# Down projection of a convolutional feed-forward block as one level of Strassen's product

### What is the reference?

```python
h2 = rms_norm(x, norm2_g)
up = depthwise_conv_seq(h2 @ w_up, conv_w, conv_b)
val, gate = jnp.split(up, 2, axis=-1)
x = x + (jax.nn.silu(gate) * val) @ w_down      # (2048 x 2816) @ (2816 x 1024)
...
return rms_norm(x, final_g)
```

### Which lines change?

The down projection becomes one level of Strassen's product: seven products in place of eight. The token, row and column dimensions are each cut in two: `th` (1024 tokens), `kh` (11 rows of 128 channels) and `ch` (512 columns). Each of the seven `PRODUCTS` names one or two pieces of the activations and the operation between them, one or two pieces of the weights and theirs, and the quadrants of the accumulator `y` that it is added to or subtracted from. A step `q` is one of 7 x 11 rows: up to two 512 KB pieces of `hidden` and up to two 256 KB pieces of `w_down` are loaded into two buffers of each kind (`araw`, `braw`), added in place by VectorE, and split into head and tail. TensorE uses a step for eight token tiles, one bank each; at the end of a product VectorE adds each bank to one or two parts of `y`, which now holds all 16 tiles (64 KB per partition), preloaded with the residual. `st`, `again`, `h2c`, `h1` and others share their space with the new buffers. The repair of the edge column between the two token halves moves into two writes to DRAM.

```diff
@@ -1526,25 +1526,27 @@
     with ExitStack() as ctx:
         m = Pool(nc, ctx, "ff")
         w = m.sb("w", [P, RING, 2, BLK], F32R)
-        with ExitStack() as first:
-            wraw = Pool(nc, first, "ff").sb("wraw", [P, 2, PER, BLK])
-        again = m.sb("again", [P, PER, 2, BLK], F32R)
         param = m.sb("param", [P, 64, 4])
         edge = m.sb("edge", [P, 4, 64])
         edge_p, edge_c, edge_n, fix = (edge[:, i, 0:n] for i, n in enumerate((UP, UP, UP, FK)))
         c = m.sb("c", [P, 2, 2, HT])
         vg = m.sb("vg", [P, 2, HT])
         val, gate = vg[:, 0], vg[:, 1]
-        st = m.sb("st", [P, 8, BLK])
-        fs = m.sb("fs", [P, KH, BLK])
-        h2c = m.sb("h2c", [P, 3, KH, 2, BLK], F32R)
-        with ExitStack() as first:
-            h1 = Pool(nc, first, "ff").sb("h1", [P, KH, 4, 2, BLK], F32R)
-        hid = m.sb("hid", [P, 2, 2, 2, BLK], F32R)
-        kraw = m.sb("kraw", [P, 2, BLK])
+        with ExitStack() as up:
+            u = Pool(nc, up, "ff")
+            st = u.sb("st", [P, 8, BLK])
+            fs = u.sb("fs", [P, KH, BLK])
+            with ExitStack() as first:
+                wraw = Pool(nc, first, "ff").sb("wraw", [P, 2, PER, BLK])
+            again = u.sb("again", [P, PER, 2, BLK], F32R)
+            h2c = u.sb("h2c", [P, 3, KH, 2, BLK], F32R)
+            h1 = u.sb("h1", [P, KH, 4, 2, BLK], F32R)
+        araw = m.sb("araw", [P, RA, 2, HT])
+        braw = m.sb("braw", [P, RB, 2, BLK])
+        hid = m.sb("hid", [P, SA, 2, HT], F32R)
+        y = m.sb("y", [P, NTOK, D])
         gain = m.sb("gain", [P, D])
         square = m.sb("square", [P, D], BF16)
-        y = m.sb("y", [P, YS, D])
         sumsq, mean, root, rstd, corr, scale = (
             m.sb(s, [P, NTOK]) for s in ("sumsq", "mean", "root", "rstd", "corr", "scale"))
         ps = m.banks()
...
@@ -1628,6 +1625,49 @@
             at_least(engine, tail_pool, sum(done))
             at_least(engine, tail_dve, len(done) - sum(done))
 
+        KD2 = FK // 2
+        PRODUCTS = (
+            (((0, 0),), None, ((0, 1), (1, 1)), ALU.subtract, ((0, 1, ALU.add), (1, 1, ALU.add))),
+            (((0, 0), (0, 1)), ALU.add, ((1, 1),), None, ((0, 1, ALU.add), (0, 0, ALU.subtract))),
+            (((0, 1), (1, 1)), ALU.subtract, ((1, 0), (1, 1)), ALU.add, ((0, 0, ALU.add),)),
+            (((1, 1),), None, ((1, 0), (0, 0)), ALU.subtract, ((0, 0, ALU.add), (1, 0, ALU.add))),
+            (((0, 0), (1, 1)), ALU.add, ((0, 0), (1, 1)), ALU.add, ((0, 0, ALU.add), (1, 1, ALU.add))),
+            (((1, 0), (1, 1)), ALU.add, ((0, 0),), None, ((1, 0, ALU.add), (1, 1, ALU.subtract))),
+            (((1, 0), (0, 0)), ALU.subtract, ((0, 0), (0, 1)), ALU.add, ((1, 1, ALU.add),)),
+        )
+        ENDS = len(PRODUCTS) - 1
+        NQ = len(PRODUCTS) * KD2
+
+        def pieces(q, side):
+            return PRODUCTS[q // KD2][2 * side]
+
+        def landed(q, side):
+
+            return 48 * PASSES + 16 * sum(len(pieces(i, side)) for i in range(q % 2, q + 1, 2))
+
+        def sums_to(q, side):
+
+            return sum(len(pieces(i, side)) == 2 for i in range(q + 1))
+
+        def tile_bank(i):
+            return (PER * LAST + 7 + i) % BANKS
+
+        def steps_done(q):
+
+            p, k = divmod(q, KD2)
+            first = 9 + 8 * (p - 1) if p else 0
+            if p == 0:
+                return k + 1
+            return first + max(k, 1)
+
+        def wait_step(engine, q):
+
+            p, k = divmod(q, KD2)
+            if k >= KD2 - 2:
+                engine.wait_ge(bank_done, TH * (p + 1))
+            else:
+                engine.wait_ge(step_used, steps_done(q))
+
         block = ctx.enter_context(nc.Block())
 
...
+            def load_raw(q):
+                p, k = divmod(q, KD2)
+                if q >= 2:
+                    sp.wait_ge(a_tail, q - 1)
+                    sp.wait_ge(w_tail, MADE + q - 1)
+                if k == 0 and p == 1:
+                    sp.wait_ge(fix_stored, 32)
+                if k == 0 and p == 2:
                     for s in range(2):
                         sp.wait_ge(hid_stored[s], 16 * FK)
-                at_least(sp, k_tail, n)
-                rows = hid_d[2 * pair * P:(2 * pair + 2) * P, b * BLK:(b + 1) * BLK]
-                sp.dma_start(kraw[:, :, :], rows.rearrange("(q p) t -> p q t", p=P)).then_inc(k_in, 16)
-
-            def load_y(b):
-                at_least(sp, y_in, 16 * TPB * b)
-                if b >= 2:
-                    sp.wait_ge(stored, 16 * TPB * (b - 1))
-                for n in range(b * TPB, (b + 1) * TPB):
-                    sp.dma_start(y[:, n % YS], x2[n * P:(n + 1) * P, :]).then_inc(y_in, 16)
+                for n, (th, kh) in enumerate(pieces(q, 0)):
+                    r = (KD2 * kh + k) * P
+                    sp.dma_start(araw[:, q % RA, n], hid_d[r:r + P, th * HT:(th + 1) * HT]).then_inc(raw_in[q % RA], 16)
+                for n, (kh, ch) in enumerate(pieces(q, 1)):
+                    r = KD2 * kh + k
+                    src = w_down[ch * PAIRS + r // 2][:, r % 2 * HALF:(r % 2 + 1) * HALF]
+                    sp.dma_start(braw[:, q % RB, n], src).then_inc(raw_in[2 + q % RB], 16)
+
+            def store_fix(part):
+                sp.wait_ge(fixed, 3 * (part + 1))
+                for s in range(2):
+                    sp.wait_ge(hid_stored[s], 16 * (FK // 2))
+                at_least(sp, fix_stored, 16 * part)
+                r = part * KD2 * P
+                dst = hid_d[r:r + KD2 * P, HT - 1:HT].rearrange("(j p) o -> p (j o)", p=P)
+                sp.dma_start(dst, fix[:, part * KD2:(part + 1) * KD2], allow_slow_non_contiguous=True).then_inc(fix_stored, 16)
+
+            def load_y(n):
+                i, (th, ch) = n % TH, ((0, 1), (1, 1), (0, 0), (1, 0))[n // TH]
+                if n == 0:
+                    sp.wait_ge(used, UPI)
+                if n == 2 * TH or n == 3 * TH:
+                    sp.wait_ge(y_in, 16 * n)
+                t, cols = TH * th + i, slice(ch * HALF, (ch + 1) * HALF)
+                sp.dma_start(y[:, t, cols], x2[t * P:(t + 1) * P, cols]).then_inc(y_in, 16)
 
             def store_y(n):
                 sp.wait_ge(y_done, n + 1)
-                sp.dma_start(out[n * P:(n + 1) * P, :], y[:, n % YS]).then_inc(stored, 16)
...
+            for q in range(2, NQ):
+                load_raw(q)
+                if q == 4:
+                    sp.wait_ge(used, UPI)
+                    every = bass.AP(final_g.tensor, final_g.offset, [[0, P], [1, D]])
+                    sp.dma_start(gain[:, :], every).then_inc(const_in, 16)
+                if q == 5:
+                    store_hid(LAST)
+                if 3 <= q < 3 + 2 * TH:
+                    load_y(2 * (q - 3))
+                    load_y(2 * (q - 3) + 1)
+                if q == 8:
+                    store_fix(1)
+                i = q - (ENDS - 1) * KD2 - 8
+                if 0 <= i < TH:
+                    store_y(i)
+            for i in range(TH):
+                store_y(TH + i)
...
-            for i in range(UPI, UPI + NBLK * DOWN):
-                w_tails(i)
+            for q in range(NQ):
+                i = MADE + q
+                pool.wait_ge(w_head, i + 1)
+                nc.gpsimd.tensor_tensor(w[:, i % RING, 1], braw[:, q % RB, 0], f32(w[:, i % RING, 0]),
+                                        ALU.subtract).then_inc(w_tail, 1)
...
+            def combine_raw(q):
+                for side, raw, made_sum in ((0, araw[:, q % RA], combined), (1, braw[:, q % RB], summed)):
+                    if len(pieces(q, side)) == 2:
+                        dve.wait_ge(raw_in[2 * side + q % 2], landed(q, side))
+                        op = PRODUCTS[q // KD2][2 * side + 1]
+                        T.tensor_tensor(raw[:, 0], raw[:, 0], raw[:, 1], op).then_inc(made_sum, 1)
+
+            def hid_tail(q):
+                dve.wait_ge(a_head, q + 1)
+                T.tensor_tensor(hid[:, q % SA, 1], araw[:, q % RA, 0], f32(hid[:, q % SA, 0]),
+                                ALU.subtract).then_inc(a_tail, 1)
+
+            def evict(p, i):
+                dve.wait_ge(bank_done, TH * p + i + 1)
+                if i == 0 and p in (0, 1, 3):
+                    dve.wait_ge(y_in, 16 * TH * {0: 2, 1: 3, 3: 4}[p])
+                outs = PRODUCTS[p][4]
+                for th, ch, op in outs:
+                    part = y[:, TH * th + i, ch * HALF:(ch + 1) * HALF]
+                    ins = T.tensor_tensor(part, part, ps[:, tile_bank(i)], op)
+                ins.then_inc(evicted, 1)
+
...
+            hid_tail(1)
             c_one_two(LAST)
+            combine_raw(2)
             sides(LAST, GATE)
+            hid_tail(2)
+            combine_raw(3)
             sides(LAST, VAL)
+            hid_tail(3)
+            combine_raw(4)
             product(LAST)
-            for b in range(NBLK):
...
+            for q in range(4, NQ):
+                if q + 1 < NQ:
+                    combine_raw(q + 1)
```

(256 more changed lines are left out.)

30 lines of the change are left out of this document (1 added, 29 removed).

### Where does the old version spend its time?

One profiled execution on the slowest core, in us unless ns is written; L12 is line 12 of the kernel. 1 busy time (PEld: TensorE's weight loads), 2 busy tenths in 40 slices (PEclk: granted clock), 3 DMA queues, 4 the chain that ended last, 5 costly groups with the idle time before them and its releaser, 6 DMA issues. The chain is left out here.

```text
span 2950.5 us, 33892 instructions
## 1 busy us (share of the span) xinstructions
PE 2737.9 (93%) x12792; PEld 2274.7 (77%) x12792; DVE 1404.5 (48%) x2280; ACT 886.3 (30%) x1595; POOL 877.5 (30%) x491
## 2 busy tenths in 40 slices
PE   7999999998768896999985999997999999999997
PEld 5888888877657785777774888885888888888886
DVE  4300000006458785544336999998565554122232
ACT  3311111112345551211224444443222223343332
POOL 1010011103222224333204666664000004555553
PEclk9999999999879997999997999998999999999999
DMA  4322144426565645555535777776666665564653
GB/s 140 97 93 72 55 133 152 148 96 220 168 155 149 162 125 165 179 186 169 174 107 208 278 280 278 275 285 221 223 221 221 222 221 193 178 204 139 206 175 111
DMA packets 235537, 522.34 MB, mean 177 GB/s; under 512 B 47732, under 2 KB 73200, under 8 KB 231664
## 3 DMA queue, kind: packets, MB, share of 16 engines
q1 hardware_dynamic: 214128, 499.21, 51.3%
q10 hardware_dynamic: 21248, 20.97, 2.1%
HBM read 336.55 MB, written 185.10 MB: 177 GB/s over the span
## 5 line engine op out<-in xcount | busy, mean ns | idle before, releaser
L2205 PE MATMUL ff_psum<-ff_w,ff_hid 128*128 128x512 f32 x2112 | 479.3, 389 | 1.3 <-POOL ff_w L1798 1.3
L2205 PEld LDWEIGHTS ff_psum<-ff_w,ff_hid 128*128 128x128 f32 x2112 | 396.4, 188 | 84.1 <-POOL ff_w L1798 1.7
L1798 POOL TENSOR_TENSOR ff_w<-ff_st,ff_w 128x512 fp32r<-128x512 f32 x176 | 249.5, 1425 | 634.0 <-ACT ff_w L2041 633.6
L1798 POOL TENSOR_TENSOR ff_w<-ff_wraw,ff_w 128x512 fp32r<-128x512 f32 x154 | 269.1, 1749 | 240.9 <-ACT ff_w L2041 240.9
L422 PE MATMUL in_psum<-in_hA,in_w 128*128 128x512 f32 x1440 | 327.9, 389 | 0.0
L422 PEld LDWEIGHTS in_psum<-in_hA,in_w 128*128 128x128 f32 x1440 | 270.4, 188 | 56.0
L2166 PE MATMUL ff_psum<-ff_h,ff_w 128*128 128x512 f32 x1056 | 247.4, 393 | 27.2 <-DVE ff_h L1864 27.2
L2166 PEld LDWEIGHTS ff_psum<-ff_h,ff_w 128*128 128x128 f32 x1056 | 200.5, 190 | 70.6 <-POOL ff_w L1798 28.6
L2166 PE MATMUL ff_psum<-ff_h,ff_again 128*128 128x512 f32 x1056 | 244.7, 391 | 4.0 <-DVE ff_h L1864 4.0
L2166 PEld LDWEIGHTS ff_psum<-ff_h,ff_again 128*128 128x128 f32 x1056 | 199.3, 189 | 45.9 <-issue 4.4
L1464 PE MATMUL mo_psum<-mo_act,mo_w 128*128 128x512 f32 x768 | 191.8, 407 | 33.8 <-POOL mo_act L1315 21.0
(11 more groups left out here) (181 smaller groups left out, 4031.2 us busy)
## 6 DMA issues: line engine op xcount, KB each, us to landing
split<-ff_w SPq DMA_DIRECT2D x154, 512.0 KB, 3.6
ff_again<-split SPq DMA_DIRECT2D x154, 512.0 KB, 4.1
ff_st<-in_w_down_dram SPq DMA_DIRECT2D x176, 256.0 KB, 2.9
ff_wraw<-in_w_up_dram SPq DMA_DIRECT2D x44, 512.0 KB, 5.7
hidden<-ff_c SPq DMA_DIRECT2D x44, 512.0 KB, 3.0
ff_kraw<-hidden SPq DMA_DIRECT2D x44, 512.0 KB, 4.3
at_bias<-shifted SPq DMA_DIRECT2D x72, 256.0 KB
in_raw<-in_w_in_dram SPq DMA_DIRECT2D x32, 512.0 KB, 5.0
```

What stands on the lines that cost most here:

```text
L1798: nc.gpsimd.tensor_tensor(split_out(i, 1), parts(i), f32(split_out(i, 0)), ALU.subtract).then_inc(w_tail, 1)
L2205: last = nc.tensor.matmul(ps[:, 4 * (1 - half) + t], hid[:, a, (b * PAIRS + pair) % 2, q, t * P:(t + 1) * P], weights(i)[:, e], start=(r = ...
```

### What were the times without the change?

| What | Value |
|---|---|
| Median of 3 executions | 2940.61 us (2940.39 to 2942.86) |
| The profiled execution's own time | 2952.27 us |
| Its span | 2950.5 us |
| Mean granted TensorE clock over the span | 0.964 |
| PE busy over the span | 2737.9 us (93%) |
| DVE / ACT / POOL busy | 1404.5 / 886.3 / 877.5 us |
| Share of the chain that ended last: PE, down projection | 15% |
| Moved by the DMA queues | 522.34 MB |

### Faster or slower?

New time over old: 1.0568, so slower.

The changed kernel takes 3110.76 us in the median (3104.94 to 3119.2, 4 runs), the kernel before 2941.74 us (2940.39 to 2951.7, 4 runs). The ratio is 1.0568, with a 95% interval from 1.0537 to 1.0599: slower by 169 us.

What follows compares the result with a forecast made beforehand. The prediction took TensorE as the down projection's limit before and serial supply after: 547 us, less 5 for the first product, against 477 gives +65, less 4 at the end; 3001 us, range 2935 to 3045.

Steps and rivals of the forecast that it cites:

- The direction and the mechanism: Down projection: load, combination and tail in series set a period of 7.4 to 8.8 us, above 5.4; chance of slower 0.84.
- the ring has some lead, so I count 21 us and seven periods per product: Down projection, product ends: the last two rows run together (11 us) and buffers are ahead; 547 us for all products.
- Evictions mostly hide.: Down projection, VectorE adding banks to y: 96 evictions of 0.68 us, mostly hidden behind the step periods.
- The end.: After the down projection's matmuls: some 4 us shorter, as the last tiles are normed one by one while others run.

### Why was the prediction wrong?

**The outcome and its main cause.** Seven products in place of eight take 264 matmuls away, 59.6 us at 0.226 us each, yet the kernel became 169 us slower (3110.8 against 2941.7 us). The cause is the order of two operations on VectorE, with two raw buffers for each operand. VectorE combines the pieces of step q+1 before it makes the tail of step q; the combination needs the loads of q+1, which wait for the tail of q-1; and the tail of q frees the buffer that the loads of q+2 wait for. So each step holds a whole load, a combination and a tail one after the other. In the chain of waits one step reads: loads issued and landed 6.3 us, combination 0.7 us, tail 1.15 us, 8.2 us in all, where TensorE needs 5.4 us. With the tail of q put ahead of the combination and nothing else changed, the kernel took 2938.0 us, 173 us less.

**The direction and the mechanism were right.** The prediction said that supply, with exactly this chain, would replace TensorE as the limit. It put the period of a step at 8.8 us where both operands are sums, 8.0 us where only the activations are, 7.4 us where only the weights are. By the starts of the tails in the trace they were, in one product of each kind, 8.55 us (seven steps, 2645.36 to 2705.18), 8.0 us (seven steps, 2551.09 to 2607.10) and 7.56 us (six steps, 2733.02 to 2778.36); the next product with two sums had 8.83 us, the next with sums of activations alone 8.53 us. The two ends of the first, from the timeline of VectorE:

```profile
2645.36 1.23 DVE L1978 TENSOR_TENSOR ff_hid<-ff_araw,ff_hid 128x1024 fp32r<-128x1024 f32 x1
...
2705.18 1.22 DVE L1978 TENSOR_TENSOR ff_hid<-ff_araw,ff_hid 128x1024 fp32r<-128x1024 f32 x1
```

**The step that failed: "the ring has some lead, so I count 21 us and seven periods per product".** The prediction let the supply of four of a product's eleven rows hide behind TensorE's work on the last two and a lead in the buffers, at 21 us for the four, and so came to 547 us for seven products. But a chain of 8 us a step that TensorE's work hardly ever holds up gains no lead on TensorE: in the 11 to 14 us of the last two rows it supplies less than two steps. All eleven rows cost a period. The prediction's own periods, taken eleven times, give 11 x (3 x 8.8 + 2 x 8.0 + 2 x 7.4) = 629 us; from the start of the first tail (2437.2) to the end of the last (3077.7) the trace has 640 us, and 24.6 us of matmuls of the last four rows follow. These 82 us (629 against 547) are the largest part of the 117 us by which the stage, 658.75 us, exceeded the 542 us counted for it (547 less 5 for the first product); the evictions make some 18 us more (below), and the rest is not broken down. Per product the spacing of the evictions was 94.4 us (five products, between the two lines below), against 78 us counted; eleven periods each give 90.2 us.

```profile
2540.39 9.65 DVE L1988 TENSOR_TENSOR ff_y<-ff_y,ff_psum 128x512 f32<-128x512 f32 x16
...
3012.28 9.65 DVE L1988 TENSOR_TENSOR ff_y<-ff_y,ff_psum 128x512 f32<-128x512 f32 x16
```

In one place before its end the chain of waits runs through TensorE, in the second product that sums weights alone:

```profile
2727.78 13.01 PE ff_psum L2304 x48
```

**"Evictions mostly hide."** They did for the most part: between products they keep VectorE busy for 53 us, and 18 us of it show. On VectorE 16 additions take 9.65 us between the tails of rows 2 and 3, behind the loads of a later row; the step in which they stand took 12.4 us (2812.62 to 2825.05), some 4 us more than its neighbours. Over the six evictions between products, the steps that hold them took 18 us more than the periods predicted for them. The other reading, that their late place costs what TensorE waited for them, 78 us, was refuted: with the evictions two steps earlier those waits vanished, the waits for tails grew by 70.6 us, and the kernel took 3113.0 us.

**The end.** Counted 4 us shorter; the stretch after the last matmul went from 15.5 to 10.2 us, 5.3 us.

**Bytes against order.** With the first piece of each operand loaded and the second left out (58% of the bytes) the kernel took 2999.2 us, with the order alone changed 2938.0 us, with both 2892.6 us; the two times without the second pieces are of one run each. In the order of the change the smaller loads were worth 112 us, in the other order 45 us; the order with all the bytes was worth 173 us: the transfer is a term of the chain, the order is the larger one. The Trainium skill, in "DMA: Bandwidth & Descriptors", section "Anatomy of one DMA", gives a DMA of the GpSimd path a fixed part of about 2 us beside its transfer. These loads are issued from SyncE, and the trace agrees in kind: in the median 256 KB of weights took 5.1 us to land with all the loads, and still 4.0 us with 58% of the bytes, so a part of the time does not go with the bytes. How large it is no run here separates. The Trainium skill, on the same page, section "Rules for kernel authors", advises to issue early and to wait late; here the wait for the load of q+1 stood ahead of the work on q that lets the next load start, and taking it out of there gave 173 us.

**The clock was hardly a separate cost.** The granted clock of the stage fell from 1.00 to 0.86, a mean between full (2.4 GHz) and half (1.2 GHz), after TensorE had begun to stand still between steps: the 24 matmuls of a step took 5.7 us after a gap of 1.3 us (at 2473.52 us) and 7.4 us after one of 2.3 us (at 2481.55 us). The Trainium skill, in "TensorE: Matmul & The Clock Gate", section "Part 1: The HAM clock gate (the "warmup" mystery)", says that an idle TensorE is clocked at half rate; the trace agrees. The lower clock lengthened matmuls that the chain mostly did not wait for: the chain of waits from 2780 to 2840 us has no matmul in it, and over the whole stage matmuls are 3.6% of it, 48 of them from 2727.78 us (13.0 us) and 36 at the end (11.0 us). At 0.226 us each these 84 would take 19 us, so that the clock cost some 5 us, an estimate.

**Where the 59.6 us are once the order is mended.** At TensorE's full pace the stage would be 1848 x 0.226 = 417.6 us. With the tail first it was 484.7 us, as long as the 480.6 us before: 434.3 us busy, at a clock of 0.95, and 50.4 us idle. With the second pieces left out besides it was 437.5 us. So the arithmetic saved is paid back to the loads: 24 matmuls, 5.4 us, need 1 to 1.5 MiB, where before they needed two loads of 256 KB of weights and half of a 512 KB load of activations, 0.75 MiB. Moving the evictions two steps earlier did not help there either (2940.0 us), though I had expected 20 to 40 us. Whether a third raw buffer would keep the gain was not tried.

### What carries over to other kernels?

In a loop whose buffers are refilled after their last use, write out for every engine's program which wait stands ahead of the instruction that frees a buffer; two buffers are one if the wait for the next load stands before the release of the last. When supply is slower than the consumer, count every step at the supply's period: no lead is built up, and a consumer's waits (for evictions, or at a low clock) are only names for the same idle time. An algorithm that trades matmuls for operand sums multiplies the loads of a step; divide the bytes of a step by its shortened time before counting the gain.

### What did the runs show of the hardware?

- The DMA engines can be filled: with the tail first they were busy to a share of 0.97 from 2460 to 2520 us, where loads of the residual were added to those of the product, and moved 296 GB/s in the first half of it and 333 GB/s in the second. TensorE was busy for only 18.12 of the last 30 us.
- GpSimd's subtraction of 128x512 took 1.36 us in the median in the changed kernel (1.26 to 1.73), and 1.54 us with the tail first (1.26 to 2.05). It was longer the more of it lay under VectorE's tail: 1.35 us with 0.24 us of overlap, 1.53 us with 0.39 us, 1.81 us with 0.67 us; beside an eviction it took 1.28 us. The cause was not tried. With the tail first this subtraction makes 8.8% of the stage's chain of waits.
- The stage began at 2432 to 2454 us in different executions, though the work ahead of it is nearly the same; the kernel before alone spread from 2931 to 2954 us over 13 runs of one chip. Differences under some 10 us in single runs say nothing here.
